# Other places for forming weight-sum sets, and the residual tiles loaded in the gate stage

## The diff under test

Sets are formed at other places. In stage A they were formed after steps 5, 7, 8, 10 and 11 (sets 0 to 4), and now after steps 4, 6, 8 and 10 (sets 0 to 3); in stage Y after `oc` 0 to 6 (sets 5 to 11), now after `oc` 0 to 7 (sets 4 to 11); in F1 after groups 4 and 19 and pairs' beats 3 and 7, now after groups 9 and 23 and beats 4 and 8. The loads of sets 2 and later have places of their own (`RAW_...`); sets 0 and 1 are still loaded at the end of the opening. The eight residual tiles, which the sync engine asked for in one go at step 8 of stage A, are asked for after the loads of `g1` and `b1`, in the first half one after each store of sets 4 to 11. In F1, P1 of the first pair and its copy come ahead of the last plain group, and the last two products of the last pair (P4 and P3) come after the first quarter of M4.

```diff
-PRE_A = {5: 0, 7: 1, 8: 2, 10: 3, 11: 4}
-PRE_Y = {oc: 5 + oc for oc in range(7)}
-PRE_F = {4: 12, 19: 13}
-PRE_BEAT = {3: 14, 7: 15}
+PRE_A = {4: 0, 6: 1, 8: 2, 10: 3}
+PRE_Y = {oc: 4 + oc for oc in range(8)}
+PRE_F = {9: 12, 23: 13}
+PRE_BEAT = {4: 14, 8: 15}
+RAW_A = {6: 2, 8: 3, 10: 4}
+RAW_Y = {oc: 5 + oc for oc in range(7)}
+RAW_F = {0: 12, 16: 13}
+RAW_PAIR = {1: 14, 5: 15}
...
# TensorE, stage_f1 (half_product is the body of the old loop over W_SEQ, unchanged)
                         group(n % 8, [(W[:, kc, ...
-                    for kind, n in W_SEQ:
+                        if n == 2 * N_CONV - 2:
+                            half_product(st, "P1", 0)
+                    for kind, n in W_SEQ[1:-2]:
+                        half_product(st, kind, n)
...
# TensorE, stage_f2
                                 if q < 3:
                                     i.then_inc(pe_fq, 1)
+                                if (m, q) == ("M4", 0):
+                                    for kind, n in W_SEQ[-2:]:
+                                        half_product(st, kind, n)
...
# ScalarE, stage_f1
                     for fc, half in f1_steps():
                         n = f1_no(st, fc, half)
+                        if n % (2 * N_CONV) == 2 * N_CONV - 1:
+                            copy(0, 0, copy1, 0, "P1", None)
...
-                        if b < N_PAIR:
+                        if 0 < b < N_PAIR:
                             copy(0, b, copy1, b % 2, "P1", ("C11", b - 1))
...
# GpSimd
-                            if st == 0 and PRE_A.get(a, 0):
-                                load_raw(PRE_A[a] + 1)
+                            if st == 0 and a in RAW_A:
+                                load_raw(RAW_A[a])
...
-                        if st == 0 and (name, half) == ("ga", 1) and PRE_Y.get(oc, N_EARLY) + 1 < N_EARLY:
-                            load_raw(PRE_Y[oc] + 1)
-                    if st == 0:
-                        load_raw(12)
+                        if st == 0 and (name, half) == ("ga", 1) and oc in RAW_Y:
+                            load_raw(RAW_Y[oc])
...
# sync engine
-                        elif kind == "su" and (a, b) == (0, 1):
-                            for tt in range(8):
-                                e.wait_ge(a_vn, st * 8 + tt + 1)
-                                e.dma_start(out=rq[tt], in_=x_d[...]).then_inc(l_x[tt], 16)
...
-                    for k in PRE_Y.values() if st == 0 else ():
-                        store_operands(k)
+                    for tt in range(8):
+                        if st == 0:
+                            store_operands(PRE_Y[tt])
+                        e.wait_ge(a_vn, st * 8 + tt + 1)
+                        e.dma_start(out=rq[tt], in_=x_d[...]).then_inc(l_x[tt], 16)
```

More of the change, by code:

```diff
@@ L678, in stage_o, with half_product @@
                         i.then_inc(pe_o, 1)
+                def half_product(st, kind, n):
+                    ib = W_PLAN["F1"][N_CONV // 2 + n]
+                    W, S = block(st, ib), Ss[n % 2]
+                    x, y, z = n % 2, 2 + n % 2, 4 + n % 2
+                    lo, hi = slice(0, 512), slice(512, 1024)
+                    if kind == "P1":
+                        slot_ready(st, ib)
+                        e.wait_ge(*((a_u, squared_no(st, "C21", n - 2) + 1) if n >= 2 else (a_relu, f1_no(st, N_CONV - 8 + x, 1) + 1)))
+                        parts = [(W[:, k, 0:128], x1T[:, k, lo]) for k in range(4)]
+                    elif kind == "P2":
+                        e.wait_ge(*((d_u, added_no(st, "C11", n - 2) + 1) if n >= 2 else (a_relu, f1_no(st, N_CONV - 8 + z, 1) + 1)))
+                        parts = [(W[:, 4 + k, 0:128], x1T[:, 4 + k, lo]) for k in range(4)]
+                    elif kind == "P6":
+                        e.wait_ge(a_copy, copy_no(st, 0, n) + 1)
+                        e.wait_ge(d_S, (st * N_PAIR + n) * 4 + 4)
+                        e.wait_ge(d_T, st * 4 + 4)
+                        parts = [(S[:, 1, k, :], Ts[1][:, k, :]) for k in range(4)]
+                    elif kind == "P7":
+                        e.wait_ge(a_copy, copy_no(st, 1, n) + 1)
+                        parts = [(S[:, 2, k, :], Ts[2][:, k, :]) for k in range(4)]
+                    elif kind == "P4":
+                        e.wait_ge(a_copy, copy_no(st, 2, n) + 1)
+                        parts = [(W[:, 4 + k, 128:256], Ts[3][:, k, :]) for k in range(4)]
+                    elif kind == "P5":
+                        e.wait_ge(*((d_u, added_no(st, "C12", n - 2) + 1) if n >= 2 else (a_relu, f1_no(st, N_CONV - 8 + y, 1) + 1)))
+                        parts = [(S[:, 0, k, :], Ts[0][:, k, :]) for k in range(4)]
+                    else:
+                        e.wait_ge(d_u, added_no(st, "C22", n) + 1)
+                        parts = [(S[:, 3, k, :], x1T[:, 4 + k, hi]) for k in range(4)]
+                    onto = kind in ("P6", "P7", "P4", "P3")
+                    bank = {"P2": z, "P5": y, "P3": y}.get(kind, x)
+                    for k, (l, r) in enumerate(parts):
+                        i = e.matmul(ps[:, bank, :], lhsT=l, rhs=r, start=k == 0 and not onto, stop=k == 3, skip_group_check=onto)
+                    i.then_inc(pe_w, 1)
@@ L933, in stage_f1, with copy @@
                 def stage_f1(st):
+                    def copy(i, n, out, bank, product, reader):
+                        e.wait_ge(pe_w, w_no(st, product, n) + 1)
+                        if reader is not None and reader[1] >= 0:
+                            e.wait_ge(d_u, added_no(st, *reader) + 1)
+                        e.activation(out=out, in_=ps[:, bank, :], func=AF.Copy).then_inc(a_copy, 1)
                     for fc, half in f1_steps():
                         n = f1_no(st, fc, half)
+                        if n % (2 * N_CONV) == 2 * N_CONV - 1:
+                            copy(0, 0, copy1, 0, "P1", None)
                         e.wait_ge(pe_f1, n + 1)
@@ L941, in stage_f1 @@
                         e.activation(out=t2[n % 4][:], in_=ps[:, n % 8, :], func=AF.Relu).then_inc(a_relu, 1)
[L943 to L947, removed]
                     def relu(kind, n, u, source):
@@ L1395, in load_raw @@
                 def load_raw(k):
-                    if k > 15:
-                        return
                     at, earlier = pre_buffer(k)
@@ L1493, in stage_f1 @@
                             load_block(o + W_PLAN["F1"][fc // 2])
-                        if st == 0 and f1_no(0, fc, half) in (13, 23):
-                            load_raw(13 if f1_no(0, fc, half) == 13 else 14)
+                        if st == 0 and f1_no(0, fc, half) in RAW_F:
+                            load_raw(RAW_F[f1_no(0, fc, half)])
                     for n in range(N_PAIR):
                         load_block(o + W_PLAN["F1"][N_CONV // 2 + n])
-                        if st == 0 and n == 4:
-                            load_raw(15)
+                        if st == 0 and n in RAW_PAIR:
+                            load_raw(RAW_PAIR[n])
                 def stage_f2(st):
@@ L1549, in _ @@
                             store_operands(PRE_A[a])
-                        elif kind == "su" and (a, b) == (0, 1):
-                            for tt in range(8):
-                                e.wait_ge(a_vn, st * 8 + tt + 1)
-                                e.dma_start(out=rq[tt], in_=x_d[st * T + tt * 128:st * T + (tt + 1) * 128, :]).then_inc(l_x[tt], 16)
                     if st:
@@ L1562, in _ @@
                     e.dma_start(out=b1[:, 0:1024], in_=b1_d.broadcast_to([128, 1024])).then_inc(l_b1, 16)
-                    for k in PRE_Y.values() if st == 0 else ():
-                        store_operands(k)
+                    for tt in range(8):
+                        if st == 0:
+                            store_operands(PRE_Y[tt])
+                        e.wait_ge(a_vn, st * 8 + tt + 1)
+                        e.dma_start(out=rq[tt], in_=x_d[st * T + tt * 128:st * T + (tt + 1) * 128, :]).then_inc(l_x[tt], 16)
                     for tt in range(8):
```

## The program it belongs to

```python
a   = b_a * conv3(c_a * h_a)                      # columns of x @ w_in
bb  = gelu(u_b) * (w_s @ LN(gelu(v_b)) + b_s)     # chunks of 128 tokens
mix = (sig(g_a) * (a @ w_pa) + sig(g_b) * (bb @ w_pb)) @ w_o
x   = LN1(ALPHA * x + mix)
hid = square(relu(x @ w_ff1))
x   = LN2(ALPHA * x + hid @ w_ff2)
```

## Where the time went without the edit

| what | before |
|---|---|
| time, median of 3 runs | 1121.56 us (1120.49 to 1121.76) |
| the profiled execution: its own time | 1121.02 us |
| its span on the slowest core | 1119.3 us |
| busy: TensorE, VectorE, ScalarE, GpSimd | 1084.9, 639.1, 350.3, 154.8 us |
| share of TensorE in the chain that ended last | 89% |
| residual tile load, 512 KB, issue to landing | 24.1 us (median of 16) |
| scratch store's reload into the ring, 512 KB | 6.1 us (median of 40) |
| mean granted TensorE clock, by core | 0.989 to 0.992 |

### Profiler output for the unedited kernel

The page is one execution under the profiler, slowest core; times in us unless marked ns, Lnnn a source line. Parts: engine busy times, 40 slices in busy tenths (PEclk is TensorE's granted clock), DMA queues, the critical chain, the costliest instruction groups (busy, mean ns, idle before and its releaser), DMA issues.

```text
span 1119.3 us, 16410 instructions; the slowest of 8 cores (1114.2 to 1119.3 us)
## 1 busy us (share of the span) xinstructions
PE 1084.9 (97%) x5472; PEld 524.0 (47%) x5472; DVE 639.1 (57%) x987; ACT 350.3 (31%) x611; POOL 154.8 (14%) x256
## 2 busy tenths in 40 slices
PE   8999995999999999999999999999999999999996
PEld 3455552544444444344455555554444444444443
DVE  2855562643336978685636645562222488767666
ACT  2233421221112447700332334222111243781032
POOL 4411210111103210020001012000000131001000
PEclk9999996999999999999999999999999999999998
DMA  9996598999968495499698448633345535427472
GB/s 149 147 174 123 82 192 178 134 161 167 155 132 141 71 149 105 109 235 216 186 165 159 107 110 165 146 71 58 63 84 94 104 57 99 100 78 147 134 204 78
DMA packets 71745, 146.35 MB, mean 131 GB/s; under 512 B 21872, under 2 KB 41840, under 8 KB 71152
## 3 DMA queue, kind: packets, MB, share of 16 engines
q0 software_dynamic: 31632, 88.09, 49.5%
q1 hardware_dynamic: 40032, 57.22, 18.5%
HBM read 210.30 MB, written 18.87 MB: 205 GB/s over the span
## 4 chain that ended last, share of the span: by engine, by line
PE 89%; DMA 6%; DVE 2%; issue 1%; ACT 1%; POOL 1%; DVEq 0%; SPq 0%; ACTq 0%; POOLq 0%
PE ps L413 50%; PE ps L762 17%; PE ps L727 9%; PE ps L677 5%; PE ps L587 5%; DMA scratch<-rep 3%; DMA ring<-wblk 2%; DMA ring<-wfirst 2%; PE ps L519 1%; PE ps L427 1%; PE ps L613 0%; POOL ring L1372 0%; POOL regR L1376 0%; DVE t L1240 0%; ACT t L950 0%
## 5 line engine op out<-in xcount | busy, mean ns | idle before, releaser
L413 PE MATMUL ps<-regR,ring 128*128 128x512 bf16 (+1 forms) x2432 | 474.4, 352 | 14.2 <-DMA ring<-wblk 14.1
L413 PEld LDWEIGHTS ps<-regR,ring 128*128 128x128 bf16 x2432 | 236.2, 98 | 233.4 <-issue 17.8
L413 PE MATMUL ps<-regP,ring 128*128 128x512 bf16 x640 | 144.0, 379 | 0.0
L762 PE MATMUL ps<-ring,regP 128*128 128x512 bf16 (+1 forms) x656 | 139.2, 374 | 0.0
L1166 DVE TENSOR_TENSOR t<-ps,t 128x512 f32<-128x512 f32 x64 | 44.1, 691 | 159.3 <-ACT t L921 159.3
L1390 POOL DMA_DIRECT2D ring<-wblk x112 | 60.7, 548 | 401.4 <-PE ps L413 336.0
L921 ACT ACTIVATE t<-ps,colv 128x512 f32<-128x512 f32 x64 | 43.8, 687 | 189.9 <-PE ps L413 189.9
L762 PEld LDWEIGHTS ps<-ring,regP 128*128 128x128 bf16 x656 | 64.2, 98 | 74.2
L413 PEld LDWEIGHTS ps<-regP,ring 128*128 128x128 bf16 x640 | 62.5, 98 | 75.8 <-issue 0.7
L1285 DVE SCALAR_TENSOR_TENSOR regQ<-regQ,ps 128x512 f32<-128x512 f32 (+1 forms) x82 | 52.6, 678 | 64.5 <-PE ps L762 64.4
L727 PE MATMUL ps<-bigW,t 128*128 128x512 bf16 x240 | 58.6, 379 | 1.8 <-ACT t L947 1.1
(11 more groups left out here) (119 smaller groups left out, 1114.4 us busy)
## 6 DMA issues: line engine op xcount, KB each, us to landing
ring<-wblk POOLq DMA_DIRECT2D x96, 512.0 KB, 9.7
ring<-scratch SPq DMA_DIRECT2D x40, 512.0 KB, 6.1
bigW<-wbig POOLq DMA_DIRECT2D x4, 2048.0 KB, 23.3
regQ<-x SPq DMA_DIRECT2D x16, 512.0 KB, 24.1
ring<-w2q POOLq DMA_DIRECT2D x16, 512.0 KB, 6.9
y<-regQ SPq DMA_DIRECT2D x15, 512.0 KB, 6.4
ring<-wblk POOLq DMA_DIRECT2D x16, 384.0 KB, 7.9
rep<-w2q POOLq DMA_DIRECT2D x10, 512.0 KB, 12.6
```

The source lines that it names most:

```text
L413: i = e.matmul(ps[:, bank, o:o + n], lhsT=l, rhs=r, start=k == 0, stop=k == len(pairs) - 1)
L762: return e.matmul(ps[:, bank, 0:n], lhsT=left(q, k, slice(t * 128, (t + 1) * 128)), rhs=W[:, k, c:c + n], start=q == 0 and k == 0 and not ...
```

## Expected

TensorE was taken to bound the kernel, so its standing still counts: 1121.6 - 14.1 (weight block) + 18.3 (set 0) + 0.3 (paired products) = 1126 us, range 1117 to 1131.

## Measured

Slower: a run takes 1.7% more time than it did.

The changed kernel takes 1140.06 us (median of 4 runs, 1138.23 to 1142.23), the kernel before 1121.66 us beside it: ratio 1.0166, 95% interval 1.0146 to 1.0186. It is 18.4 us slower. All 8 cores are slower: their spans in the profiled executions are 1128.1 to 1140.6 us, before 1114.2 to 1119.3 us.

What follows compares the result with a forecast made beforehand.

Steps and rivals of the forecast that it cites:

- Set 0: Stage A: formed after step 4 while its load still lands at 89.7 us, so TensorE stands for about 18.3 us.
- The way to the other side: Stage A: set 0's load lands before about 72 us, TensorE never notices, kernel ends near 1108 us; chance of faster 0.17.
- The 14.1 us for a weight block: TensorE's longest wait: all 14.1 us go, with two convolution steps between a set's store and the load waiting for it.
- - 14.1 + 18.3 + 0.3: Whole kernel: weight-block wait gone, set 0's wait added, paired products added; from 1121.6 us to 1126 us.
- The half-clock restart is paid in both kernels: TensorE after the long idle: the slow restart occurs before and after the change, so it got no term.
- The paired products: F1: P4 gains about 0.9 us per half, early P1 0.5 us, P7 loses 2.6 us; together about +0.3 us.

## Looking back

### Why the prediction was right in its direction and wrong in its size

**The main cause.** The kernel is 18.4 us slower because three things were moved to places where something waits for them: the forming of set 0 (the first of the 16 sets of weight sums), the eight residual tiles, and the forming of set 15 (the last). Together they cost 30.7 us, while the rest of the change, above all the better spacing of the sets and their loads, gives back 12.1 us (both from ratios, which put the loss at 18.6 us). With set 0 formed after step 5 again, the residual tiles asked for at step 8 again and set 15 formed a beat earlier, the kernel takes 0.9892 of the time before. The largest of the three is set 0: with it alone put back, 13.1 us are gone.

**Set 0, right.** The prediction was a wait of 18.3 us on TensorE, because set 0 is formed a step earlier while its load lands when it did. VectorE idled 20.37 us before it and TensorE stood for 16.3 us (13.9 to 16.5 over the cores). The way to the other side, a load that lands before 72 us because fewer transfers compete, did not come: it landed at 87.6 us.

**The 14.1 us for a weight block, right, with its reason.** They were to go because two steps now lie between a set's store and the load that waits for it. They went, and stayed away (3.3 us at most on any core) when the residual tiles were back at step 8 and the wait for set 0 was undone. Set 1's store then still took 16.1 us, but the load that needs its buffer came 22 us after it, where GpSimd had stood 29.5 us for it before.

**The step that failed: the sum, "- 14.1 + 18.3 + 0.3".** It counted moving the residual tiles out of stage A as part of a gain and gave their new place no term, and it had no term for set 15's later beat.
- The gate stage was full without the tiles' 4 MB. With the tiles, set 0 and set 15 all put back, its transfer engines were busy 0.97 of the time from 250 to 300 us and 1.00 from 300 to 340; on the slowest core the store of the stage's last set went out 4.3 us after the next stage's first matmul, and TensorE did not wait. In the changed kernel, with the tiles in the stage, this store went out 7.6 us after that matmul, the stores of every other set, those in the second buffer, took 21 to 24 us (without the tiles 20.6, a median of four), and TensorE waited 1.7 us for gate products and 5.9 us ahead of F1. Moved alone, with the other two things undone, the tiles cost 11.4 us (ratio 0.9994 against 0.9892); put back alone in the changed kernel they give 5.8 us.
- The sync engine asks for the blocks of M4, the first product of F2, only after it has stored the last set. Formed a beat later, that was at 481.8 us, 3 us before TensorE wanted the first block: a wait of 7.9 us. Moved alone, set 15 costs 4.9 us (ratio 0.9936 against 0.9892).

The waits of these two come to 15.5 us, and moved alone they cost 16.3 us together; the prediction fell short by 14 us.

**"The half-clock restart is paid in both kernels", right for the wait it spoke of.** It is paid once before, after the 14.1 us, and once after for set 0; but the two waits without a term bring two more. M4's first 16 matmuls took 5.61 us after their wait, and 3.62 us where set 15 was put back and the wait was gone: 2.0 us for one restart, so about 4 us more for two (an estimate for the other one; TensorE's busy time as a whole grew by 2.3 us).

**The paired products, half right.** They were to cost 0.3 us together. P7 of the first pair was to lose 2.6 us behind a set formed after the last plain group; it waits 2.7 us. P4's wait of 0.9 us in each half was to go, and an early P1 to give 0.5 us. In the first half P4's wait went. In the second half nothing came of it: the wait of 0.89 us at P4 before is one of 0.91 us at P7 after. In all the products' waits for copies rose from 2.9 to 4.7 us:

```profile
1010.05 1.02 PE L727 MATMUL ps<-bigW,ring 128*128 128x512 bf16 x4 [0.89 <-ACT t L947]
```

```profile
975.67 1.02 PE L717 MATMUL ps<-bigW,t 128*128 128x512 bf16 x4 [0.91 <-ACT t L951]
```

**What stays open.** The three put back singly bought 21.6 us and together 30.7. In part the record shows why: the waits that were left grew. With set 0 alone put back, the waits for the gate's last products and ahead of F1 came to 8.2 us (median of the cores) in place of 4.1, and M4's to 7.8 in place of 5.9; with set 15 alone put back, the former came to 6.2. So the tiles make TensorE wait twice as long where it does not stand for set 0 (8.2 us too where they alone are moved). That the stand of 16 us gives the transfers time to catch up would explain it, but was not shown. Part is chance: the intervals of the ratios are some 0.002 to 0.004 to either side, 11.4 and 4.9 us are differences of ratios from two chips, and with set 15 alone moved 7 of 8 cores paid a slow restart after the 2.7 us at P7, a wait that was there before set 15 came into play; with all three put back only 2 did. Set 0 moved alone, with the other two undone, was not run.

### What to carry to other kernels

Work put into an engine's order of program needs its data there by then: moving the forming of a set without moving its load turned a harmless idle of 5.74 us on VectorE into 16.3 us on TensorE. When a transfer is moved out of a stage, price it where it goes, by what is queued behind it there and how much slack that has. The DMA share alone does not tell: it was 0.97 and 1.00 where nothing waited and 1.04 and 1.06 with the tiles. And look at what an engine's order puts behind the thing that is made later: here the store of the last set, which only the last quarter of M4 reads, held back the reloads of the first three.

### What the runs showed of the hardware

- The tiles went out on the sync engine and the weight blocks on GpSimd, and still the tiles slowed the blocks: with the tiles alone moved, a block of 512 KB landed in 17.8 us in the median of 16 (205 to 345 us) in place of 13.3, and the stores of the sets spanned 125.7 us in place of 116.1. The Trainium skill, "DMA: Bandwidth & Descriptors", section "Issuing engines are not separate DMA queues", says that transfers of the scalar, sync and GpSimd engines end up on the same 16 DMA engines and interleave there; these runs agree.
- TensorE's clock stood at 0.50 to 0.64 of full speed for some 5 us after waits of 5.9, 7.9, 14.1 and 16.3 us alike: the wait of 5.9 us was followed by 4.7 us at 0.52, the one of 16.3 us by 5 us at 0.59.
- After a short wait the clock may fall or not. The same 2.71 us at P7 of the first pair was followed by 5 us at 1.00 on the slowest core of the changed kernel and by 5 us at 0.66 on that of the kernel with set 15 alone moved; there 16 matmuls ran in those 5 us in place of 24. What decides it was not found.
